# Experts' up products: which operand is loaded and which moves, and 112 places an expert instead of 128

## The edit

In the up products each piece of 128 x 128 weights is loaded and 112 token places move, so that the hidden values come out with the hidden index on the partitions; two halves of w1 and two of w3 stand side by side in one PSUM bank, 112 columns each. The transposes are gone: ScalarE and VectorE split the gated values straight from SBUF. The down products load 112 columns of the gated values and move 512 columns of w2 as before. The sparse path is taken up to 112 tokens an expert. The core of the diff (the same widths in the copies, the gate and the scatter are left out):

```
+PLACES = 112
...
         def turned(area, b):
 
-            return parts(area + b % 2 * 512 + TOK, TOK)
+            return parts(area + b % 2 * 512 + TOK, 2 * PLACES)
+
+        def turned_part(area, b, f):
+
+            return turned(area, b)[:, f * PLACES:(f + 1) * PLACES]
...
             def slots_up(i, q, k_half, block, xh, xl):
...
                 for kk in range(4):
                     k = 4 * k_half + kk
-                    mm = product(bank[block % 2][:, :], parts(xh + k * P, P), parts(xl + k * P, P),
-                                 view(PARTS, slot_at(q) + kk * TOK, [[1024, 2], [1, TOK]]),
-                                 view(ring_low[r], kk * TOK, [[1024, 2], [1, TOK]]), k == 0, k == KT - 1)
+                    for c in range(4):
+                        w = c // 2 * 1024 + kk * TOK + c % 2 * P
+                        mm = product(bank[block % 2][:, c * PLACES:(c + 1) * PLACES], parts(slot_at(q) + w, P), ring_low[r][:, w:w + P],
+                                     parts(xh + k * P, PLACES), parts(xl + k * P, PLACES), k == 0 and c == 0, k == KT - 1,
+                                     skip_group_check=True)
...
             def slots_down(i, q, block, b, acc):
...
-                        mm = product(bank[acc + c][:, :], turned(FSB, b)[:, f * P:(f + 1) * P],
-                                     turned(FGB, b)[:, f * P:(f + 1) * P], high[:, w], ring_low[r][:, w],
+                        mm = product(bank[acc + c][0:PLACES, :], turned_part(FSB, b, f), turned_part(FGB, b, f), high[:, w], ring_low[r][:, w],
...
             def slots_expert(i, e):
...
-                    pe.wait_ge(sem("gated"), i * 28 + (BLK1 + block + 1))
-                    for f in range(2):
-                        mm = pe.transpose(bank[6 + b % 2][:, f * P:(f + 1) * P],
-                                          FG[:, b % 2 * 512 + f * P:b % 2 * 512 + (f + 1) * P], ident)
-                    mm.then_inc(sem("x_turned"), 1)
...
-                with pe.If(most <= P):
+                with pe.If(most <= PLACES):
...
-                    tt(turned(FGB, b), bank[6 + b % 2][:, 0:TOK], turned(FSB, b).bitcast(F32), ALU.subtract)\
+                    g = b % 2 * 512
+                    tt(turned(FGB, b), FG[:, g:g + 2 * PLACES], turned(FSB, b).bitcast(F32), ALU.subtract)\
...
-                    se.wait_ge(sem("x_turned"), i * 28 + (block + 1))
-                    act(turned(FSB, b), bank[6 + b % 2][:, 0:TOK], ACT.Copy).then_inc(sem("x_turned_high"), 1)
+                    g = b % 2 * 512
+                    se.wait_ge(sem("gated"), i * 28 + (BLK1 + block + 1))
+                    act(turned(FSB, b), FG[:, g:g + 2 * PLACES], ACT.Copy).then_inc(sem("x_turned_high"), 1)
```

More of the change, by code:

```diff
@@ L318, in turned @@
         def turned(area, b):
-            return parts(area + b % 2 * 512 + TOK, TOK)
+            return parts(area + b % 2 * 512 + TOK, 2 * PLACES)
+        def turned_part(area, b, f):
+            return turned(area, b)[:, f * PLACES:(f + 1) * PLACES]
         MOE = UN["moe"]
-        XHL = ((22528, 23552), (26624, WORK))
+        XHL = ((22528, 23552), (HB, HB + 1024))
         XSLOT = (XW, XW + UNIT, XW + 2 * UNIT, SEL)
@@ L941, in scatter @@
                         for part, at_e in enumerate((y_high(e), 8192 + e * 1024)):
-                            mm = pe.matmul(half((0, 1, 4, 5)[t // 2], t % 2), parts(at_e + t * P, P), parts(SELT + e * TOK, TOK),
+                            mm = pe.matmul(half((0, 1, 4, 5)[t // 2], t % 2), parts(at_e + t * P, P)[0:PLACES, :], parts(SELT + e * TOK, TOK)[0:PLACES, :],
                                            start=(e == 0 and part == 0), stop=(e == EXPERTS - 1 and part == 1))
@@ L1624, in slots_gate @@
                 ve.wait_ge(sem("unit_done"), i * 84 + (MOE + q + 1))
-                tt(FG[:, g:g + TOK], FS[:, g:g + TOK], bank[block % 2][:, TOK:2 * TOK], ALU.mult).then_inc(sem("gated"), 1)
+                tt(FG[:, g:g + 2 * PLACES], FS[:, g:g + 2 * PLACES], bank[block % 2][:, 2 * PLACES:4 * PLACES], ALU.mult)\
+                    .then_inc(sem("gated"), 1)
             def slots_expert_v(i, e):
@@ L1659, in slots_expert_v @@
                     if e < EXPERTS - 2:
-                        high = PARTS[:, bass.ds(i * 2048 + (e * 1024 + c * 512), 512)]
+                        high = PARTS[0:PLACES, bass.ds(i * 2048 + (e * 1024 + c * 512), 512)]
                     else:
-                        high = parts(y_high(e) + c * 512, 512)
-                    ins = ve.scalar_tensor_tensor(PARTS[:, bass.ds(i * 2048 + (8192 + e * 1024 + c * 512), 512)],
-                                                  bank[4 - e % 2 * 2 + c][:, :], SM[:, SLOT_GATE + e % 2:SLOT_GATE + e % 2 + 1],
+                        high = parts(y_high(e) + c * 512, 512)[0:PLACES, :]
+                    ins = ve.scalar_tensor_tensor(PARTS[0:PLACES, bass.ds(i * 2048 + (8192 + e * 1024 + c * 512), 512)],
+                                                  bank[4 - e % 2 * 2 + c][0:PLACES, :],
+                                                  SM[0:PLACES, SLOT_GATE + e % 2:SLOT_GATE + e % 2 + 1],
                                                   high.bitcast(F32), ALU.mult, ALU.subtract)
@@ L2217, in _ @@
                 most = ve.value_load(SMU[0:1, 24:25], min_val=0, max_val=TOK)
-                with ve.If(most <= P):
+                with ve.If(most <= PLACES):
                     experts_slots_v()
@@ L2778, in expert_silu @@
                 se.wait_ge(sem("gated"), i * 28 + (BLK1 + block - 1))
-                src = bank[block % 2][:, 0:TOK] if width == TOK else bank[2 * (block % 2)][:, :]
+                src = bank[2 * (block % 2)][:, :] if width == 512 else bank[block % 2][:, 0:width]
                 act(FS[:, g:g + width], src, ACT.Silu).then_inc(sem("silu"), 1)
@@ L2796, in slots_expert_s @@
                     if block + 1 < BLK1 * EXPERTS:
-                        expert_silu(i, q + 1, block + 1, TOK)
+                        expert_silu(i, q + 1, block + 1, 2 * PLACES)
                     if q + 5 < units:
@@ L2805, in slots_expert_s @@
                     if e < EXPERTS - 2:
-                        high = PARTS[:, bass.ds(i * 2048 + (e * 1024 + c * 512), 512)]
+                        high = PARTS[0:PLACES, bass.ds(i * 2048 + (e * 1024 + c * 512), 512)]
                     else:
-                        high = parts(y_high(e) + c * 512, 512)
-                    act(high, bank[4 - e % 2 * 2 + c][:, :], ACT.Copy, scale=SM[:, SLOT_GATE + e % 2:SLOT_GATE + e % 2 + 1])\
+                        high = parts(y_high(e) + c * 512, 512)[0:PLACES, :]
+                    act(high, bank[4 - e % 2 * 2 + c][0:PLACES, :], ACT.Copy,
+                        scale=SM[0:PLACES, SLOT_GATE + e % 2:SLOT_GATE + e % 2 + 1])\
                         .then_inc(sem("y_high"), 1)
@@ L2834, in experts_slots_s @@
                 slots_high(0, 4)
-                expert_silu(0, 1, 0, TOK)
+                expert_silu(0, 1, 0, 2 * PLACES)
                 for i in range(EXPERTS // 2 - 1):
@@ L3010, in _ @@
                 most = se.value_load(SMU[0:1, 24:25], min_val=0, max_val=TOK)
-                with se.If(most <= P):
+                with se.If(most <= PLACES):
                     experts_slots_s()
```

## What the kernel has to compute

```
def moe_swiglu(h, router_w, router_b, w1, w3, w2):
    logits = hf @ router_w + router_b
    top_logit, top_idx = lax.top_k(logits, TOP_K)          # 2 of 8
    top_w = jax.nn.softmax(top_logit, axis=-1)
    ...
    def expert_block(args):
        toks, e = args
        xb = h_pad[toks]
        return (jax.nn.silu(xb @ w1[e]) * (xb @ w3[e])) @ w2[e]
    ...
    y = y * row_w[:, None]
    out = jax.ops.segment_sum(y, row_tok, num_segments=T + 1)[:T]
```

## Where the time went without the edit

| | before |
|---|---|
| time, median of 2 runs | 3046.25 us (3045.85 to 3046.65) |
| profiled execution: time, span | 3046.76 us, 3045.0 us |
| mean granted clock of TensorE | 0.985 |
| TensorE matmul busy | 2960.5 us (97%), 20734 instructions |
| TensorE weight load busy | 2654.7 us (87%) |
| VectorE busy | 2386.2 us (78%) |
| ScalarE busy | 1649.8 us (54%) |
| HBM read, mean rate | 698.5 MB, 230 GB/s |

### One profiled run, no edit

How to read it: one execution, slowest core, us unless ns; L and a number is a source line. 1 busy time by engine, 2 the same in 40 slices (tenths; PEclk the granted TensorE clock), 3 DMA queues, 4 the chain that set the end, 5 groups by cost and what they waited for, 6 DMA issues and landing times.

```text
span 3045.0 us, 49738 instructions
## 1 busy us (share of the span) xinstructions
PE 2960.5 (97%) x20734; PEld 2654.7 (87%) x20734; DVE 2386.2 (78%) x2714; ACT 1649.8 (54%) x1628; POOL 74.3 (2%) x82
## 2 busy tenths in 40 slices
PE   7999999999999999999999999999989999998999
PEld 7998999999988788888888888899979998986898
DVE  7978688848675888888889888798987766658676
ACT  3445444345453777777777777643334434435543
POOL 0002000000010000000000000000000000100000
PEclk8999999999999999999999999999999999999999
DMA  8650488735403799999999999845325535541353
GB/s 358 255 192 14 164 321 311 268 125 179 153 11 129 262 367 367 369 366 368 364 372 369 361 370 369 332 165 181 125 95 203 187 139 180 194 167 41 134 184 124
DMA packets 130029, 703.11 MB, mean 231 GB/s; under 512 B 11184, under 2 KB 15552, under 8 KB 74048
## 3 DMA queue, kind: packets, MB, share of 16 engines
q1 hardware_dynamic: 118816, 650.30, 58.0%
q0 software_dynamic: 6880, 48.24, 4.1%
q10 hardware_dynamic: 4160, 2.12, 0.3%
HBM read 698.50 MB, written 1.07 MB: 230 GB/s over the span
## 4 chain that ended last, share of the span: by engine, by line
PE 90%; DVE 7%; ACT 2%; issue 1%; DMA 0%; ACTq 0%; SPq 0%; DVEq 0%
PE banks L545 21%; PE banks L546 21%; PE banks L547 21%; PE banks L557 7%; PE banks L558 4%; PE banks L481 2%; DVE big L1460 1%; DVE ring_low L1460 1%; PE banks L660 1%; DVE tail L1460 1%; PE banks L908 1%; PE banks L491 1%; PE banks L570 1%; PE banks L929 1%; PE banks L572 1%
## 5 line engine op out<-in xcount | busy, mean ns | idle before, releaser
L1460 DVE TENSOR_TENSOR ring_low<-ring,parts 128x2048 fp32r<-128x2048 f32 x594 | 1353.6, 2288 | 271.3 <-ACT parts L2637 239.9
L545 PE MATMUL banks<-parts 128*128 128x256 f32 (+1 forms) x3440 | 1087.2, 316 | 7.2 <-DVE ring_low L1460 4.8
L2637 ACT ACTIVATE parts<-ring 128x2048 fp32r<-128x2048 f32 x258 | 494.5, 1917 | 746.5 <-PE banks L547 519.9
L2767 ACT ACTIVATE parts<-ring 128x2048 fp32r<-128x2048 f32 x336 | 645.0, 1920 | 215.0 <-DMA ring<-in_wall 210.1
L547 PE MATMUL banks<-parts,ring_low 128*128 128x256 f32 x2544 | 717.9, 282 | 0.0
L545 PEld LDWEIGHTS banks<-parts 128*128 128x128 f32 x3440 | 651.4, 189 | 47.6 <-issue 7.3
L546 PE MATMUL banks<-tail_parts,parts 128*128 128x256 f32 x2032 | 573.3, 282 | 0.0
L547 PEld LDWEIGHTS banks<-parts,ring_low 128*128 128x128 f32 x2544 | 482.4, 190 | 0.0
L546 PEld LDWEIGHTS banks<-tail_parts,parts 128*128 128x128 f32 x2032 | 383.2, 189 | 1.9 <-issue 1.9
L557 PE MATMUL banks<-tail_parts,parts 128*128 128x512 f32 x1008 | 354.9, 395 | 2.4 <-DVE ring_low L1460 1.3
L547 PE MATMUL banks<-parts,tail_parts 128*128 128x512 f32 x896 | 352.6, 393 | 0.0
(11 more groups left out here) (488 smaller groups left out, 3710.0 us busy)
## 6 DMA issues: line engine op xcount, KB each, us to landing
ring<-in_wall SPq DMA_DIRECT2D x616, 1024.0 KB, 6.6
big<-in_wall POOLq DMA_DIRECT2D x40, 1024.0 KB, 5.8
big<-in_w_k POOLq DMA_DIRECT2D x1, 2048.0 KB, 8.3
big<-in_w_v POOLq DMA_DIRECT2D x1, 2048.0 KB, 14.5
big<-bias_table ACTq DMA_DIRECT2D x2, 1024.0 KB, 11.7
constants<-in_con SPq DMA_DIRECT2D x1, 1249.5 KB, 10.3
x<-in_x SPq DMA_DIRECT2D x1, 1024.0 KB, 6.9
big<-big POOLq DMA_DIRECT2D x16, 64.0 KB, 4.9
```

The source lines that it names most:

```text
L545: pe.matmul(o, high, in_high, start=start, stop=False, **kw)
L1460: return ve.tensor_tensor(out, a, b, op)
L2637: act(parts(w_high(room, n), UNIT), ring[n % RING][:, :], ACT.Copy).then_inc(sem("w_high"), 1)
L2767: act(parts(slot_at(q), UNIT), ring[r][:, :], ACT.Copy).then_inc(sem("x_high"), 1)
```

## Expected

The prediction took TensorE to bound the experts' stretch, with DMA almost level. Up products at 0.115 us add 5.3 us a block, about 590 us over 112 blocks, on the kernel before: 3635 us, range 3570 to 3715.

## Measured

Run time went up by 18.4%.

| | before | after |
|---|---|---|
| time, median of 2 runs | 3046.25 us | 3609.03 us (3607.82 to 3610.23) |
| ratio of the times | | 1.1838, 95% interval 1.1819 to 1.1857 |
| span of the profiled execution | 3045.0 us | 3605.9 us |
| TensorE matmul busy, instructions | 2960.5 us, 20734 | 3520.3 us, 28574 |

What follows compares the result with a forecast made beforehand.

Steps and rivals of the forecast that it cites:

- TensorE is the path in the experts: Experts' stretch, 1010 to 1965 us: TensorE always busy at clock 1.00 sets the time; DMA, 98% busy, gets slack.
- the pace of the new products: Experts' up products: each 128 x 128 load with 112 columns behind it takes 0.114 us or slightly more.
- Its sum: Experts' up products: 96 x 0.115 = 11.0 us instead of 5.74, 5.3 us more a block, about 590 us over 112.
- the case that it gave for no loss: Experts' up products: columns alone set 0.050 us, 4.8 us a block; DMA holds 3040 us; chance within 2% 0.06.

## Afterwards

### Why the prediction was right

The main cause is the weight load. The change moved the up products from 24 a block, with 512 columns behind each load, to 96 with 112 columns behind each, and a load of 128 x 128 fp32r weights takes TensorE 0.112 us at full clock, as well with 64 or 224 columns behind it as with 112. Here a step is the time from the start of one product to the start of the next. This was shown by changing one size at a time in the changed kernel: with 224 columns moving instead of 112 it took 3597.94 us and the step stayed at 0.112 us; with 64 weight columns loaded instead of 128, and as many products, the step fell to 0.058 us and the kernel to 3033.88 us, below the 3047.34 us of the kernel before beside it.

Point by point:

- The prediction said that TensorE is the path in the experts and stays so. It did: it is busy for all of a 200 us window before and after, at granted clock 1.00, while the DMA share fell from 0.98 to 0.69.
- It took the pace of the new products from another stream of the trace before, 32 products with 48 columns behind loads of the same size, at 0.114 us each. The step became 0.112 us against the 0.115 that it reckoned with. The kernel takes those 32 products in plain float32 and not in the split type fp32r; that the two share a pace was assumed, on loads that last 192 and 188 ns, and came true. The page "TensorE: Matmul & The Clock Gate" of the Trainium skill, section "LDWEIGHTS (loading the stationary operand)", puts the load at the number of weight columns divided by 1.2, in ns, so that an estimate by that page is 107 ns for 128 columns and 53 ns for 64. The trace agrees within a tenth at full clock: 112 and 58 ns a step.
- Its sum, 5.3 us more a block and 590 us in all, was 5% too large. The up products take 96 x 0.112 = 10.7 us, not 11.0, and the block before took 8.57 us, not the 8.5 of its sum; a block went from 8.57 to 13.47 us, 4.9 us more, which is 549 us over 112 blocks.
- One term was missing: at the start of the stretch the granted clock stood at 0.50 for one block's up products, 96 x (0.213 - 0.112) = 9.7 us, and for the first eight down products behind them, 1.6 us. Together with the 549 us this makes 560 us, of 560.9 between the two spans. With 224 columns moving, the clock was low for 3.4 us there instead of 24, and the kernel was 11 us faster. By chance this term and the sum's excess went against each other.
- The step that missed is in the case that it gave for no loss: were the loads free and the columns alone the pace, the transfers, 98% busy, would hold the stretch where it is, at 3040 us. In the kernel before without its transposes they went from 368 to about 375 GB/s and the time to 3031.41 us; in the changed kernel with half the load they ran at as much and the time was 3033.88 us. A DMA share of 0.98 still had some 2% to give. This did not touch the forecast, since that case did not come.

### What to carry to other kernels

Which operand is loaded and which moves is a choice of how many loads there are: count the loads, price each at the step that a stream with few moving columns shows in the kernel's own trace, and move enough columns behind each that the load hides. Here that takes more than 224 columns, since 224 were still free; in another stage of the kernel before, 256 columns behind such a load make a step of 0.119 us (27 steps in 3.22 us from 499.74 us on), just above the load's 0.112. In this kernel it paid to load the tokens and move the weights, even at the price of the transposes: these cost 0.22 us a block, and leaving them out alone gave 15.9 us in all, while moving the tokens cost 4.9 us a block net. Where few columns move behind each load, look at the granted clock as well, in short stretches of the trace.

### What the runs showed of the hardware

A TensorE that is never idle can still be granted half the clock. In the changed kernel with 64 columns behind each load instead of 112 it was busy for 4.00 us of a 4 us window at 0.50, the lower of its two levels, 1.2 GHz; the clock rose while products with 512 columns ran and fell again among those with 64, the experts ran at a mean of 0.61 to 0.65 in windows of 200 us, and the kernel took 4405.55 us. In every kernel here TensorE waits 2.15 us at one place at the start of the experts. Behind that wait, in one trace each, the clock held at 1.00 in the kernel before and with half the load, was at 0.50 for 3.4 us with 224 columns behind each full load, and for 24 us with 112, until products with 512 columns ran; from there on it stayed at 1.00 with 112 columns to the end of the experts. Why it fell behind the wait in some of them and not in others, no run here shows. The page "TensorE: Matmul & The Clock Gate" of the Trainium skill, section "Part 1: The HAM clock gate", says that the gate is set by how busy the engine has been; these rows do not agree if busy is read as never idle, and the measurement decides.

The weight load follows the granted clock: 0.112 us a step at 1.00 and 0.213 us at 0.50, the latter with 64, with 112 and with 224 columns behind it alike.
